# FFN convolution: VectorE reads the three taps from the PSUM bank and squares; ScalarE's padded copy goes; GpSimd forms the edge sums from two carried columns

## The diff under test

ACT no longer copies bank a, nor squares in the filler; DVE reads the three taps from the bank, adds two shifted products into columns of the sum, and squares. Bank a is thus released by DVE's last convolution operation (`fcv`; in a sample tile this stands behind two more small DVE operations) and no longer by ACT's copy (`fcp`). In sample tiles DVE saves the last two columns of the bank in `car`, and POOL makes from the two carried ones what the first two columns lack, in `ed`, which DVE adds. POOL's memsets of the padding go.

```diff
@@ -162,7 +162,7 @@
     xn = [A("xn%d" % i, [128, D], BF16) for i in range(2)]
     GM = A("GM", [128, D], F32)
     GF = A("GF", [128, D], F32)
-    tb = [A("tb%d" % i, [128, 516], F32) for i in range(8)]
+    tb = [A("tb%d" % i, [128, 512], F32) for i in range(8)]
     ov = [A("ov%d" % i, [128, 258], F32) for i in range(4)]
     bo = [A("bo%d" % i, [128, 128], BF16) for i in range(4)]
     junk = A("junk", [128, D], BF16)
@@ -185,6 +185,7 @@
     cw = A("cw", [128, NFC, 4], F32)
     flg = A("flg", [128, 2], F32)
     car = A("car", [128, NFC, 2], F32)
+    ed = A("ed", [128, 4, 2], F32)
     h2e = A("h2e", [128, 8, 2], BF16)
     nbR = A("nbR", [128, 8, 1], BF16)
     st = A("st", [128, 128], F32)
@@ -595,7 +596,7 @@
                         for kc in range(8):
                             j = e.matmul(out=pb[:, 0:2], lhsT=wv[:, kc, (c % 2) * 128:(c % 2 + 1) * 128], rhs=h2e[:, kc, :], start=(kc == 0), stop=(kc == 7))
                         j.then_inc(sem["p_e"], 1)
-                    pb = fbank(("a", f0 + c), "fcp", f0 + c + 1, banks)
+                    pb = fbank(("a", f0 + c), "fcp" if sample else "fcv", f0 + c + 1 - (2 * NFC if sample else 0), banks)
                     n("tick")
                     part(pb, wv, c % 2, a_src, 0)
                     yield
@@ -909,39 +910,19 @@
             for beat in range(NFC + 2):
                 yield
                 c = beat - 1
-                if 0 <= c < NFC:
+                if 0 <= c < NFC and tail:
                     x = f0 + c
                     if x >= 3:
                         w.wait_ge("z", x - 2)
                     w.wait_ge("fcv", x + 1)
-                    if tail:
-                        e.activation(out=tb[5 + x % 3][:, 0:T], in_=tb[2 + x % 3][:, 0:T], func=AF.Gelu_apprx_tanh).then_inc(sem["fth"], 1)
-                    else:
-                        e.activation(out=tb[5 + x % 3][:, 0:T], in_=tb[2 + x % 3][:, 0:T], func=AF.Square, scale=GC0).then_inc(sem["fsq"], 1)
+                    e.activation(out=tb[5 + x % 3][:, 0:T], in_=tb[2 + x % 3][:, 0:T], func=AF.Gelu_apprx_tanh).then_inc(sem["fth"], 1)
                 yield
                 c = beat
                 if c < NFC:
                     x = f0 + c
-                    a = tb[x % 2]
                     if t is S0:
                         w.wait_ge("p_e", c + 1)
-                        if x >= 2:
-                            w.wait_ge("fcv", x - 1)
-                            w.wait_ge("car", x - 1 - 2 * NFC)
-                        e.activation(out=a[:, 0:2], in_=PB[psb["e", c]][:, 0:2], func=AF.Copy).then_inc(sem["fe"], 1)
-                    w.wait_ge("p_a", x + 1)
-                    if x >= 2:
-                        w.wait_ge("fcv", x - 1)
-                    if sample:
-                        if x - 2 >= 2 * NFC:
-                            w.wait_ge("car", x - 1 - 2 * NFC)
-                        dst, src = a[:, 2:514], PB[psb["a", x]]
-                    else:
-                        if c == 0:
-                            w.wait_ge("pad", 2 * (t["f"] + 1))
-                        dst = a[:, 0:516].rearrange("p (b c) -> p b c", b=2)[:, :, 1:257]
-                        src = PB[psb["a", x]].rearrange("p (b c) -> p b c", b=2)
-                    e.activation(out=dst, in_=src, func=AF.Copy).then_inc(sem["fcp"], 1)
+                        e.activation(out=car[:, c, :], in_=PB[psb["e", c]][:, 0:2], func=AF.Copy).then_inc(sem["fe"], 1)
                 yield
                 c = beat - 1
                 if 0 <= c < NFC and not tail:
@@ -1314,6 +1294,11 @@
                 if 0 <= c < NFC and not tail:
                     x = f0 + c
                     tq = tb[5 + x % 3]
+                    if x >= 3:
+                        w.wait_ge("z", x - 2)
+                    w.wait_ge("fcv", x + 1)
+                    e.scalar_tensor_tensor(out=tq[:, 0:T], in0=tb[2 + x % 3][:, 0:T], scalar=GC0 * GC0, in1=tb[2 + x % 3][:, 0:T], op0=ALU.mult,
+                                           op1=ALU.mult).then_inc(sem["fsq"], 1)
                     w.wait_ge("fsq", x + 1)
                     e.scalar_tensor_tensor(out=tq[:, 0:T], in0=tq[:, 0:T], scalar=1.0, in1=tb[2 + x % 3][:, 0:T], op0=ALU.add, op1=ALU.mult).then_inc(sem["fpo"], 1)
                 yield
@@ -1325,22 +1310,28 @@
                         w.wait_ge("vg", w.at("v"))
                     if x >= 3:
                         w.wait_ge("z", x - 2)
-                    w.wait_ge("fcp", x + 1)
+                    w.wait_ge("p_a", x + 1)
+                    a, ac = PB[psb["a", x]], tb[2 + x % 3][:, 0:T]
                     if sample:
-                        if f == 2:
-                            w.wait_ge("fe", c + 1)
-                        else:
-                            w.wait_ge("crs", x - 3 * NFC + 1)
-                        at = [tb[x % 2][:, i:i + T] for i in range(3)]
-                        ac = tb[2 + x % 3][:, 0:T]
+                        taps = [(2, a, ac), (1, a[:, 0:T - 1], ac[:, 1:T]), (0, a[:, 0:T - 2], ac[:, 2:T])]
                     else:
-                        at = [tb[x % 2][:, 0:516].rearrange("p (b c) -> p b c", b=2)[:, :, i:i + 256] for i in range(3)]
-                        ac = tb[2 + x % 3][:, 0:T].rearrange("p (b c) -> p b c", b=2)
-                    e.tensor_scalar(out=ac, in0=at[2], scalar1=cw[:, c, 2:3], scalar2=cw[:, c, 3:4], op0=ALU.mult, op1=ALU.add).then_inc(sem["fc1"], 1)
+                        a2, ac2 = (v.rearrange("p (b c) -> p b c", b=2) for v in (a, ac))
+                        taps = [(1, a, ac), (0, a2[:, :, 0:255], ac2[:, :, 1:256]), (2, a2[:, :, 1:256], ac2[:, :, 0:255])]
+                    i, src, dst = taps[0]
+                    e.tensor_scalar(out=dst, in0=src, scalar1=cw[:, c, i:i + 1], scalar2=cw[:, c, 3:4], op0=ALU.mult, op1=ALU.add).then_inc(sem["fc1"], 1)
+                    i, src, dst = taps[1]
                     w.wait_ge("fc1", x + 1)
-                    e.scalar_tensor_tensor(out=ac, in0=at[1], scalar=cw[:, c, 1:2], in1=ac, op0=ALU.mult, op1=ALU.add).then_inc(sem["fc2"], 1)
+                    e.scalar_tensor_tensor(out=dst, in0=src, scalar=cw[:, c, i:i + 1], in1=dst, op0=ALU.mult, op1=ALU.add).then_inc(sem["fc2"], 1)
+                    i, src, dst = taps[2]
                     w.wait_ge("fc2", x + 1)
-                    e.scalar_tensor_tensor(out=ac, in0=at[0], scalar=cw[:, c, 0:1], in1=ac, op0=ALU.mult, op1=ALU.add).then_inc(sem["fcv"], 1)
+                    if not sample:
+                        e.scalar_tensor_tensor(out=dst, in0=src, scalar=cw[:, c, i:i + 1], in1=dst, op0=ALU.mult, op1=ALU.add).then_inc(sem["fcv"], 1)
+                    else:
+                        e.scalar_tensor_tensor(out=dst, in0=src, scalar=cw[:, c, i:i + 1], in1=dst, op0=ALU.mult, op1=ALU.add).then_inc(sem["fc3"], 1)
+                        w.wait_ge("fed", x - 2 * NFC + 1)
+                        e.tensor_copy(out=car[:, c, :], in_=a[:, T - 2:T]).then_inc(sem["fcp"], 1)
+                        w.wait_ge("fc3", x - 2 * NFC + 1)
+                        e.tensor_tensor(out=ac[:, 0:2], in0=ac[:, 0:2], in1=ed[:, c % 4, :], op=ALU.add).then_inc(sem["fcv"], 1)
                 yield
             w.wait_ge("x1", w.at("x1s"))
             w.wait_ge("y", 4 * f)
@@ -1602,30 +1593,24 @@
             f = t["f"]
             f0 = NFC * f
             sample = t["kind"] == "s"
-            if not sample:
-                w.wait_ge("abd", 2 * w.at("rope"))
-                w.wait_ge("fcv", f0)
-                for i in range(2):
-                    e.memset(ap=tb[i][:], constant=0.0).then_inc(sem["pad"], 1)
             for beat in range(NFC + 2):
                 yield
                 c = beat
-                if c < NFC and f >= 3:
-                    x = f0 + c
-                    w.wait_ge("fcv", x - 1)
-                    w.wait_ge("car", x - 3 * NFC + 1)
-                    if c == 0:
-                        w.wait_ge("abd", 2 * w.at("rope"))
-                        w.wait_ge("car", x - 2 * NFC)
-                    e.tensor_copy(out=tb[x % 2][:, 0:2], in_=car[:, c, :]).then_inc(sem["crs"], 1)
-                yield
-                yield
                 if c < NFC and sample:
                     x = f0 + c
-                    w.wait_ge("fcp", x + 1)
-                    if f >= 3:
-                        w.wait_ge("crs", x - 3 * NFC + 1)
-                    e.tensor_copy(out=car[:, c, :], in_=tb[x % 2][:, 512:514]).then_inc(sem["car"], 1)
+                    if f == 2:
+                        w.wait_ge("fe", c + 1)
+                    else:
+                        w.wait_ge("fcp", x - 3 * NFC + 1)
+                    k = n("ed")
+                    if k >= 4:
+                        w.wait_ge("fcv", x - 3)
+                    e.tensor_scalar(out=ed[:, c % 4, :], in0=car[:, c, :], scalar1=cw[:, c, 0:1], scalar2=None, op0=ALU.mult).then_inc(sem["fe0"], 1)
+                    w.wait_ge("fe0", k + 1)
```

(26 more changed lines are left out.)

## What the kernel has to compute

```python
def conv_ffn(h, p):
    a, g = jnp.split(h @ p["w_up"], 2, axis=-1)
    a = lax.conv_general_dilated(a, p["conv_w"][:, None, :], window_strides=(1,), padding=((CONV_W // 2, CONV_W // 2),),
                                 dimension_numbers=("NWC", "WIO", "NWC"), feature_group_count=D_FF) + p["conv_b"]
    return (jax.nn.gelu(a) * g) @ p["w_down"]
```

## The kernel as it stood

| | |
|---|---|
| median of 3 runs | 3543.07 us (3256.82 to 3580.17) |
| the profiled execution | 3265.56 us, span of its slowest core 3264.0 us |
| spans of the 8 cores | 3228.9 to 3264.0 us |
| PE busy | 2811.5 us, 86% |
| ACT busy | 1854.8 us, 57% |
| DVE busy | 1438.8 us, 44% |
| POOL busy | 548.9 us, 17% |
| chain that ended last | PE 68%, DVE 7%, ACT 6%, POOL 2% |
| stretch 2600 to 2900 us (attention with filler) | PE 290.42, ACT 255.11, DVE 134.04 us busy |

### One profiled run, no edit

One profiled execution on the slowest core, in us unless ns is written; L12 is line 12 of the kernel. 1 busy time (PEld: TensorE's weight loads), 2 busy tenths in 40 slices (PEclk: granted clock), 3 DMA queues, 4 the chain that ended last, 5 costly groups with the idle time before them and its releaser, 6 DMA issues.

```text
span 3264.0 us, 70255 instructions; the slowest of 8 cores (3228.9 to 3264.0 us)
## 1 busy us (share of the span) xinstructions
PE 2811.5 (86%) x24388; PEld 1561.5 (48%) x24388; DVE 1438.8 (44%) x3634; ACT 1854.8 (57%) x2705; POOL 548.9 (17%) x1095
## 2 busy tenths in 40 slices
PE   2699884976777899999899989899999899997998
PEld 1344432433354555554555544555554555553443
DVE  2444417427413455225455225444325455324654
ACT  1334313322274788873888863787773788872222
POOL 2334304104102100012000012000002111011111
PEclk9898895986898999999999999999999899998999
DMA  9999759999766333355233245233246323235453
GB/s 194 201 206 218 174 172 154 202 228 111 219 223 229 113 115 119 99 180 187 79 112 124 99 165 188 76 102 116 82 134 226 108 92 128 84 115 182 146 200 123
DMA packets 188618, 491.64 MB, mean 151 GB/s; under 512 B 16240, under 2 KB 101232, under 8 KB 164464
## 3 DMA queue, kind: packets, MB, share of 16 engines
q1 hardware_dynamic: 129488, 439.43, 41.3%
q0 software_dynamic: 58784, 47.71, 12.0%
HBM read 468.33 MB, written 88.75 MB: 171 GB/s over the span
## 4 chain that ended last, share of the span: by engine, by line
PE 68%; DMA 7%; issue 7%; DVE 7%; ACT 6%; SPq 3%; POOL 2%; DVEq 0%; ACTq 0%; POOLq 0%
PE B L496 15%; PE B L578 9%; PE S L475 9%; PE B L355 7%; PE S L355 7%; PE B L652 5%; PE S L361 5%; PE B L361 4%; ACT pTf L854 3%; DMA xb<-xs 3%; DMA ring<-Wscr 2%; PE S L578 2%; PE S L634 1%; PE B L634 1%; SPq L1710 1%
## 5 line engine op out<-in xcount | busy, mean ns | idle before, releaser
L854 ACT ACTIVATE pTf<-S 128x1024 bf16<-128x1024 f32 (+1 forms) x1328 | 1224.6, 977 | 262.1 <-PE S L475 257.4
L496 PE MATMUL B<-KV,pTf 128*128 128x129 bf16 x10048 | 716.6, 225 | 10.7 <-DVE ov L1177 6.3
L496 PEld LDWEIGHTS B<-KV,pTf 128*128 128x128 bf16 x10048 | 595.5, 99 | 156.1 <-issue 149.5
L475 PE MATMUL S<-qT,KV 64*128 64x256 bf16 (+1 forms) x5312 | 444.2, 273 | 110.1 <-ACT pTf L854 79.1
L578 PE MATMUL B<-h2f,ring 128*128 128x512 bf16 x1760 | 443.9, 383 | 22.5 <-DVE z L1310 21.0
L475 PEld LDWEIGHTS S<-qT,KV 64*128 64x128 bf16 x5312 | 188.8, 95 | 414.7 <-issue 385.4
L1474 POOL TENSOR_SCALAR st<-st 128x1 f32<-128x1 f32 x356 | 91.2, 256 | 1633.7 <-DVE ov L1200 1254.2
L578 PEld LDWEIGHTS B<-h2f,ring 128*128 128x128 bf16 x1760 | 158.6, 98 | 156.3 <-issue 27.2
L355 PE MATMUL B<-hT,ring 128*128 128x512 bf16 (+1 forms) x968 | 212.4, 379 | 24.0 <-DMA ring<-Wscr 12.0
L1476 POOL TENSOR_TENSOR st<-st,mhalf 128x1 f32<-128x1 f32 x356 | 220.7, 620 | 53.7 <-POOL st L1474 1.3
L355 PE MATMUL S<-hT,ring 128*128 128x512 bf16 (+1 forms) x984 | 207.8, 370 | 0.9 <-DMA ring<-Wscr 0.9
(11 more groups left out here) (186 smaller groups left out, 3247.4 us busy)
## 6 DMA issues: line engine op xcount, KB each, us to landing
ring<-Wscr SPq DMA_DIRECT2D x182, 1024.0 KB, 6.0
KV<-Vscr SPq DMA_DIRECT2D x120, 390.0 KB, 4.0
KV<-Kscr SPq DMA_DIRECT2D x120, 384.0 KB, 3.3
xb<-xs SPq DMA_DIRECT2D x66, 512.0 KB, 8.9
X1scr<-xb SPq DMA_DIRECT2D x24, 512.0 KB, 8.2
xb<-X1scr SPq DMA_DIRECT2D x24, 512.0 KB, 6.9
Wscr<-w_up POOLq DMA_DIRECT2D x22, 512.0 KB, 21.6
Vscr<-KV SPq DMA_DIRECT2D x9, 1040.0 KB, 21.0
```

What stands on the lines that cost most here:

```text
L475: j = e.matmul(out=PB[2 * P + mm][:, kt * Tq:(kt + 1) * Tq], lhsT=K[r, c0 + kt * 128:c0 + kt * 128 + 128], rhs=qT[r, h, a * Tq:(a + 1) * T ...
L496: j = e.matmul(out=PB[4 + s][:, mm * 129:(mm + 1) * 129], lhsT=pT[(a0 + i) % 4][:, mm, kt * Tq + s * 128:kt * Tq + s * 128 + 128], rhs=V, ...
L854: e.activation(out=pT[x % 4][:, :, 0:2 * Tq], in_=S[x % 2][:, :].rearrange("p (m c) -> p m c", m=2)[:, :, 0:2 * Tq], func=AF.Exp, scale=0. ...
```

## A guess before measuring

PE was taken to set the pace where FFN chunks fill the attention; +44 + 3 - 8 = +39 us on 3265.56, 1.2%, put on the median 3543.07 us gave 3585 us, range 3265 to 3640 us.

## Measured

Change in run time: +2.7%.

The kernel became slower: the ratio of its time to that of before is 1.027, with a 95% interval of 1.0237 to 1.0304. The medians over all executions are 3353.91 us (3348.79 to 3455.24, 4 runs) after and 3410.62 us (3256.82 to 3580.17, 4 runs) before; they can't be set side by side, as in some executions, of either kernel, the cores of one die run at a lower clock and take some per cent longer, and the ratio leaves those out. In the profiled executions the spans of the slowest cores are 3351.1 us after and 3264.0 us before, 87.1 us apart.

What follows compares the result with a forecast made beforehand.

Steps and rivals of the forecast that it cites:

- The likeliest class: Whole kernel: a time within 2% of before, chance 0.70, against 0.06 for faster and 0.24 for slower by over 2%.
- ACT's relief gives 8 us: FFN chunks filling the attention: ACT loses a 0.60 us copy and a square per chunk; at most about 13 us, 8 counted.
- g waits for the convolution where a transpose has just taken the other bank: FFN chunks filling the attention: some 40 transposes, a quarter in each position, 40 x (3.1 + 1.3) / 4 = 44 us lost.
- The place read from the profile before: The row where g begins at 1730.90 and the convolution ended at 1733.63: PE would wait 3 us there.
- Usually the next user of the bank comes two parts later, which is enough: Bank a in the attention's FFN chunks: held about 2.5 us instead of 0.60 us, usually still free in time.
- About 2.5 us for three taps: Bank a: free about 2.5 us after its last matmul, when DVE's three taps are through, instead of 0.60 us.
- The 0.4 us for the carried columns: Sample tiles: bank a comes free about 0.4 us later still, for the carried columns.
- 3 us lost in the FFN that runs alone: Lone FFN: a chunk takes 3.64 us, DVE grows from 2.9 to about 3.6 us a chunk, so 3 us added.
- Clearly slower, 2.6%: Whole kernel: about 3635 us if DVE passes PE by 0.6 us a lone-FFN chunk (26 us) and output copies queue 20 us.

## Review

### Why the prediction was right in its main cost, wrong in two steps and too small in size

The main cause of the slowdown is that the bank of a is held until DVE's last tap, where ACT's copy of 0.60 us used to free it, and that another user comes for it in between. With that hold alone put into the old kernel, no operation added, it took 3323.92 us against a mean of 3254.3 us, 2.1% more, out of the 2.7% (87 us between the profiles) of the whole change. The rest comes mainly from DVE's square: without it the changed kernel measured 1.0189, with it 1.027. It stands ahead of the next convolution in DVE's queue and lengthens the hold (PE's waits for the convolution 59.3 us without it, 73.1 with it), and it makes ACT's tanh, and the exponentials behind that, late (PE's wait for them 72.8 us without it, 81.5 with it).

- **Forecast: 3585 us, 1.2% over before, range 3265 to 3640 us, within 2% most likely.** The median after, 3353.91 us, lies in the range, but that says little: the range had been set wide for the spread of the executions, and 3585 us was reckoned on a median before of 3543.07 us. The likeliest class was missed: the ratio is 1.027, more than twice the 1.2%, and slower by over 2% had been given 0.24.
- **"ACT's relief gives 8 us."** In sum it gave none: PE's wait for exponentials was 79.1 us before and 81.5 us after. The step took both operations as relief, and only the copy is. With the taps read from the bank and the square left on ACT, the wait fell to 72.8 us, 6.3 us less. With only the square moved to DVE it rose to 91.7 us: ACT's tanh needs the argument that DVE forms behind the square, and ACT stood idle 24.4 us ahead of tanh, 8.7 us before. So the square's part of this step failed.
- **"g waits for the convolution where a transpose has just taken the other bank, 3.1 us behind a's second part and 1.3 us before it, 44 us in all."** This held in mechanism and sum, less so in its terms. The place read from the profile before, forecast at 3 us, shows a wait of 2.99 us. Over the four stretches the two positions lost 28.3 us in 7 transposes (4.0 each) and 20.6 us in 12 (1.7 each), 48.9 us, where ten of each had been counted; with the hold alone they lost 43.2 us. With a and g tied to banks of their own, the same instructions in the same order, they lost 2.3 us, and the kernel came back from 1.027 to 1.016.
- **"Usually the next user of the bank comes two parts later, which is enough."** This is the main step that failed. It was thought through for a and g, and not for the transpose, which is itself a user of the bank. Between g's parts it lands on a's bank, and behind g's second part as well: 20.4 us in 11 transposes and 10.0 us in 9, 30.4 us that no term of the sum had. The hold alone gives 6.2 and 0.1 us of it; the rest came with the taps and the square on DVE, and behind g's second part most of it is the exponentials, for which PE waited 8.7 us there and 0.9 us before. Nor did two parts suffice where DVE began late: in one such place it had first to wait for POOL's norms of the attention output and then to square, and the convolution ended 6.1 us after the last matmul of a (1633.20 to 1639.31). In the stretches between transposes little or nothing was lost (-0.3 us; -0.9 to 8.5 us over six cores, each against itself), so there the step is about right.
- **"About 2.5 us for three taps."** The first tap took 808 ns from the bank, 547 ns from the copy; the two others about 750 ns in both kernels. The 2.5 us holds: from 1766.49 to 1769.02 in the timeline of after it is 2.53 us. The 0.4 us for the carried columns was too much: it is their copy that frees the bank in a sample tile, 0.07 us behind the last tap (3154.98 to 3155.05 in the rows below), and the sum with `ed` comes behind it. The Trainium skill, "VectorE: DVE Perf Modes", section "Why PSUM operands drop a tier", says that a float32 operand in PSUM keeps VectorE at its single rate, as PSUM has one read port for it where SBUF has two; the trace agrees for the one-input operation, 547 to 808 ns, and the two-input ones didn't change.
- **"3 us lost in the FFN that runs alone."** None was: from the first matmul of its first up projection (88.3 us late) to the end (86.8 us late) the delay didn't grow. The 3.64 us that the prediction took for a chunk is the distance of DVE's chunks before, in which DVE waited 0.79 us for ACT's copy; PE's own is 3.49 us in both kernels, and the banks there let DVE trail behind. Without that wait DVE's chunks start 3.48 us apart after (3152.47 and 3155.95 in the rows below), just PE's pace.
- **"Clearly slower, 2.6%, if DVE passed PE in the FFN that runs alone (26 us) and output copies came late (20 us)."** The size is near the measured 2.7%, but by chance: that FFN lost nothing, and PE's wait for the output copies was 6.8 us, 6.3 before.

PE in that FFN, before and after (32 matmuls are two chunks; the next such group starts 6.98 us later in both), then two chunks of DVE after:

```profile
3061.68 7.14 PE L578 MATMUL S<-h2f,ring 128*128 128x512 bf16 x32
```

```profile
3136.49 7.14 PE L579 MATMUL S<-h2f,ring 128*128 128x512 bf16 x32
```

```profile
3152.47 0.81 DVE L1321 TENSOR_SCALAR tb<-S,cw 128x512 f32<-128x512 f32 x1
...
3154.23 0.75 DVE L1330 SCALAR_TENSOR_TENSOR tb<-S,cw,tb 128x510 f32<-128x510 f32 x1
3154.90 0.15 DVE L1332 COPY car<-S 128x2 f32<-128x2 f32 x1
3155.09 0.16 DVE L1334 TENSOR_TENSOR tb<-tb,ed 128x2 f32<-128x2 f32 x1
3155.27 0.69 DVE L1290 SCALAR_TENSOR_TENSOR z<-tb,S 128x512 bf16<-128x512 f32 x1
...
3155.95 0.81 DVE L1321 TENSOR_SCALAR tb<-S,cw 128x512 f32<-128x512 f32 x1
```

DVE has no gap left there. An estimate from these rows: with 3.48 us against PE's 3.49, one more operation of 0.15 us would make it the limit.

What stays open: that the square's own 0.6%, with the copy kept, comes by the late tanh is read from the waits (8.1 us more for exponentials in the up projections, a little less for z); no run took that wait away by itself. A hold without transposes wasn't tried, so that transposes trigger the loss rests on where it falls and on the bank assignment.

### What to carry to other kernels

An eviction from PSUM does two jobs, it moves data and it frees the bank; before it is saved by letting a longer chain read the bank, list everyone who takes a bank from that pool, the occasional transpose too, and work out for each position how long after the last write it comes. The regular distance (two parts, 4.9 us from 1730.90 to 1735.77 in the timeline of before) hides the irregular client that pays. And the hold ends not after the reader's own operations but after whatever stands ahead of them in the reader's queue. Work moved off a busy engine, too, relieves it only where what stays there doesn't wait for it: the copy's going shortened PE's wait for exponentials by 6.3 us, the square's, which tanh waits for, lengthened it by 12.6 us.

### What the hardware showed besides

A wait of 3 us cost PE more than the 3 us. Windows of the profile of after around one wait of g's first part for the convolution, 2.99 us long (PE busy, granted clock, DMA share, GB/s):

```profile
1764.00:1766.20 2.20, 2.17 (x29) 1.00 0.04 15
1766.20:1769.10 2.90, 0.00 (x0) 0.90 0.66 190
1769.10:1772.00 2.90, 2.84 (x14) 0.51 0.22 83
1772.00:1775.00 3.00, 3.00 (x39) 1.00 0.00 0
```

PE stood still in the second window, and the granted clock, 0.90 there, is 0.51 in the third, half of full: 1.2 GHz in place of 2.4. The four matmuls that had waited took 1.86 us where such four take 1.03. By 1772.00 the clock is back. So this position lost 4.0 us a transpose (28.3 us in 7) where the waits alone were 2.9 us (20.5 us in 7). In the up projections 73 matmuls of after took over 500 ns (median 380), 32 of before. The Trainium skill, "TensorE: Matmul & The Clock Gate", section "Part 1: The HAM clock gate (the "warmup" mystery)", describes a gate that halves the array's clock by how busy TensorE has lately been; by that rule the trace agrees, with 0.51 right behind the 2.9 us in which PE did nothing.
